# A two-layer hybrid model with MLA and GLA on one core: MLA's first steps in another order, and the GLA scan's last sums of squares on ScalarE

**Profile.** One profiled execution on the slowest core, in us unless ns is written; L12 is line 12 of the kernel. 1 busy time (PEld: TensorE's weight loads), 2 busy tenths in 40 slices (PEclk: granted clock), 3 DMA queues, 4 the chain that ended last, 5 costly groups with the idle time before them and its releaser, 6 DMA issues.

```text
span 2487.1 us, 31895 instructions
## 1 busy us (share of the span) xinstructions
PE 2383.8 (96%) x12806; PEld 1923.9 (77%) x12806; DVE 1272.8 (51%) x2606; ACT 1019.9 (41%) x1865; POOL 339.9 (14%) x410
## 2 busy tenths in 40 slices
PE   8999999999999999999999999999999999999987
PEld 7767777877777867777787877788778777788756
DVE  5464665543343545466543433543665666543585
ACT  4444323433232344433343322343555554373672
POOL 1012000100000102200100000400223425000320
PEclk9999999999999999999999999999999999999999
DMA  5212223334433222222233343321000102132111
GB/s 173 93 56 74 83 77 102 96 117 142 161 103 126 73 91 69 76 69 93 85 129 134 119 166 123 132 63 39 27 1 19 35 18 95 43 102 93 35 60 51
DMA packets 108146, 214.11 MB, mean 86 GB/s; under 512 B 11337, under 2 KB 22456, under 8 KB 107872
## 3 DMA queue, kind: packets, MB, share of 16 engines
q1 hardware_dynamic: 95936, 172.51, 20.8%
q0 software_dynamic: 12064, 39.57, 4.9%
HBM read 207.81 MB, written 4.24 MB: 85 GB/s over the span
## 4 chain that ended last, share of the span: by engine, by line
PE 82%; DVE 9%; ACT 5%; issue 2%; POOL 1%; DMA 1%; SPq 0%; DVEq 0%; ACTq 0%; POOLq 0%
PE ps L762 24%; PE ps L764 22%; PE ps L763 22%; DVE w_lo L735 2%; PE ps L2650 2%; PE ps L2671 2%; ACT w_hi L724 1%; PE ps L2072 1%; PE ps L2522 1%; PE ps L1354 1%; PE ps L1376 1%; PE ps L1727 1%; PE ps L1364 1%; PE ps L1715 1%; PE ps L919 1%
## 5 line engine op out<-in xcount | busy, mean ns | idle before, releaser
L735 DVE TENSOR_TENSOR w_lo<-w_stage,w_hi 128x1024 fp32r<-128x1024 f32 (+4 forms) x328 | 378.0, 1194 | 533.6 <-ACT w_hi L724 531.3
L724 ACT ACTIVATE w_hi<-w_stage 128x1024 fp32r<-128x1024 f32 (+4 forms) x328 | 313.5, 1005 | 449.1 <-PE ps L764 448.7
L762 PE MATMUL ps<-hx_hi,w_hi 128*128 128x512 f32 (+2 forms) x1080 | 427.9, 396 | 2.7 <-DVE hx_lo L899 2.7
L763 PE MATMUL ps<-hx_lo,w_hi 128*128 128x512 f32 (+2 forms) x1080 | 415.6, 385 | 0.0
L764 PE MATMUL ps<-hx_hi,w_lo 128*128 128x512 f32 (+2 forms) x1080 | 415.4, 385 | 0.0
L762 PEld LDWEIGHTS ps<-hx_hi,w_hi 128*128 128x128 f32 (+1 forms) x1080 | 202.2, 187 | 59.5 <-issue 19.0
L764 PEld LDWEIGHTS ps<-hx_hi,w_lo 128*128 128x128 f32 (+1 forms) x1080 | 202.1, 187 | 42.8
L763 PEld LDWEIGHTS ps<-hx_lo,w_hi 128*128 128x128 f32 (+1 forms) x1080 | 202.5, 188 | 40.8 <-issue 1.4
L762 PE MATMUL ps<-w_hi,hx_hi 128*128 128x512 f32 (+2 forms) x576 | 215.9, 375 | 0.0
L764 PE MATMUL ps<-w_hi,hx_lo 128*128 128x512 f32 (+2 forms) x576 | 208.0, 361 | 0.0
L763 PE MATMUL ps<-w_lo,hx_hi 128*128 128x512 f32 (+2 forms) x576 | 207.9, 361 | 0.0
(11 more groups left out here) (455 smaller groups left out, 4161.8 us busy)
## 6 DMA issues: line engine op xcount, KB each, us to landing
w_stage<-in_w_ff SPq DMA_DIRECT2D x64, 1024.0 KB, 5.3
w_stage<-in_w_in SPq DMA_DIRECT2D x44, 1024.0 KB, 5.0
ada_stage<-in_ada_w POOLq DMA_DIRECT2D x24, 1024.0 KB, 5.7
w_stage<-in_gla_w_in SPq DMA_DIRECT2D x12, 1024.0 KB, 5.2
w_stage<-in_w_out SPq DMA_DIRECT2D x8, 1024.0 KB, 5.1
w_stage<-in_mla_w_in SPq DMA_DIRECT2D x6, 1024.0 KB, 5.3
w_stage<-in_w_proj_att SPq DMA_DIRECT2D x4, 1024.0 KB, 5.0
w_stage<-in_w_proj_mlstm SPq DMA_DIRECT2D x4, 1024.0 KB, 5.1
```

The lines of the kernel that those rows point to most:

```text
L724: q.e.activation(hi[:, k, :], self.staged(i)[:, k, :], ACT.Copy).then_inc(*S.w_hi.of(part))
L735: q.e.tensor_tensor(lo[:, k, :], self.staged(i)[:, k, :], hi[:, k, :].bitcast(F32), ALU.subtract).then_inc(*S.w_lo.of(part))
L762: e.matmul(out, a[0], b[0], start=start, stop=False)
L763: e.matmul(out, a[0], b[1], start=False, stop=False)
```

**Old kernel.**

| what | before |
|---|---|
| time, median of 3 runs | 2488.15 us (2487.43 to 2489.4) |
| the profiled execution: its own time, its span | 2489.54 us, 2487.1 us |
| TensorE (PE) busy | 2383.8 us (96%) |
| VectorE (DVE) busy | 1272.8 us (51%) |
| ScalarE (ACT) busy | 1019.9 us (41%) |
| GpSimd (POOL) busy | 339.9 us (14%) |
| chain that ended last, by engine | PE 82%, DVE 9%, ACT 5%, issue 2% |

**Computes.**

```python
# MLA, 16 heads (q, k of 64+32, v of 64); 512 tokens of x see 768 keys, 256 tokens of the context see 256
q = (rms_norm_2(cq, q_norm_g) @ w_uq).reshape(b, n, MLA_HEADS, MLA_NOPE + MLA_ROPE)
kv = (rms_norm_2(ckv, kv_norm_g) @ w_ukv).reshape(b, n, MLA_HEADS, MLA_NOPE + MLA_V)
if rotate: q_rope = axial_rope(q_rope, row, col)
...
s = jnp.einsum('bqhrd,bkhd->bhrqk', qi, k) * scale
p = jax.nn.softmax(s, axis=-1)
return jnp.einsum('bhrqk,bkhe->bqhre', p, v)
# GLA, 4 heads, forward and backward scan over the sequence, then
o = of + flip(ob)
o = rms_norm_2(o, o_norm_g)          # needs the sum of o*o per token and head
return (o * jax.nn.silu(gate)) @ w_out
```

**Patch.** The steps at which the third query tile is turned move from s = 0 to s = 1, and its lower half likewise; the lower halves of the other tiles go one step earlier each and stand ahead of the rotation of the next tile on VectorE. The splits of the next weights move from s = 5 and 7 to s = 9 and 13. In the scan, for n of 5 to 7 (`XT` is 4) the sum of squares moves from VectorE to an activation with an accumulator on ScalarE, which waits for VectorE's addition; the PSUM bank stays taken until it is done. The first mean is taken after the last addition and waits for ScalarE's sums.

```diff
-    PRODUCT_AT, TURN_AT, COPY_AT, ROTATE_AT, LOWER_AT = {1: 3, 2: 4, 4: 5}, {0: 2, 3: 3, 5: 4, 7: 5}, {1: 3, 2: 4, 4: 5}, {2: 3, 3: 4, 5: 5}, {0: 2, 4: 3, 6: 4, 8: 5}
+    PRODUCT_AT, TURN_AT, COPY_AT, ROTATE_AT, LOWER_AT = {1: 3, 2: 4, 4: 5}, {1: 2, 3: 3, 5: 4, 7: 5}, {1: 3, 2: 4, 4: 5}, {2: 3, 3: 4, 5: 5}, {1: 2, 3: 3, 5: 4, 7: 5}
...
     # act_mla_attention
-            if s == 5 or s == 7 and g < 3:
+            if s == 9 or s == 13 and g < 3:
                 self.act_split(q)
...
     # dve_mla_attention
+            if s in self.LOWER_AT:
+                self.dve_group_turn(q, g, "uq", self.LOWER_AT[s])
             if s in self.ROTATE_AT:
                 self.dve_group_token(q, g, T + self.ROTATE_AT[s])
-            if s in self.LOWER_AT:
-                self.dve_group_turn(q, g, "uq", self.LOWER_AT[s])
             if n <= s < n + 4:
                 next(following)
-            if s == 5 or s == 7 and g < 3:
+            if s == 9 or s == 13 and g < 3:
                 self.dve_split(q)
...
+    SUMMED_ON_ACT = XT + 1
...
     # pe_scan, "out"
                 self.full[b] = [(S.o_both if d else S.o_first, (h, ch))]
+                if n >= self.SUMMED_ON_ACT:
+                    self.full[b].append((S.act, ("sum", h, ch)))
...
     # act_scan
+            elif step == "out" and n >= self.SUMMED_ON_ACT:
+                at = GH * ch + h
+                q.wait_ge(S.o_both, (h, ch))
+                q.e.activation(self.ps[:, b, GDV:2 * GDV], self.o[:, ch, h * GDV:(h + 1) * GDV], ACT.Square,
+                               accum_out=self.tiny[:, at:at + 1]).then_inc(*S.act.of(("sum", h, ch)))
...
     # dve_scan, "out" backward
-                q.e.tensor_tensor(oc, self.ps[:, b, 0:GDV], oc, ALU.add).then_inc(*S.dve.of())
-                q.wait_ge(S.dve, LAST)
-                q.e.tensor_tensor_reduce(out=self.ps[:, b, GDV:2 * GDV], in0=oc, in1=oc, scale=1.0, scalar=0.0, op0=ALU.mult, op1=ALU.add,
-                                         accum_out=self.tiny[:, GH * ch + h:GH * ch + h + 1]).then_inc(*S.o_both.of((h, ch)))
-                if (h, ch) == (GH - 1, 1):
+                if n >= self.SUMMED_ON_ACT:
+                    q.e.tensor_tensor(oc, self.ps[:, b, 0:GDV], oc, ALU.add).then_inc(*S.o_both.of((h, ch)))
+                else:
+                    q.e.tensor_tensor(oc, self.ps[:, b, 0:GDV], oc, ALU.add).then_inc(*S.dve.of())
+                    q.wait_ge(S.dve, LAST)
+                    q.e.tensor_tensor_reduce(out=self.ps[:, b, GDV:2 * GDV], in0=oc, in1=oc, scale=1.0, scalar=0.0, op0=ALU.mult, op1=ALU.add,
+                                             accum_out=self.tiny[:, GH * ch + h:GH * ch + h + 1]).then_inc(*S.o_both.of((h, ch)))
+                if (h, ch) == (GH - 1, 0):
                     self.dve_output_mean(q, 0)
...
     # dve_output_mean
                 q.wait_ge(S.o_both, (h, t))
+                if 2 * XT - 1 - t >= self.SUMMED_ON_ACT:
+                    q.wait_ge(S.act, ("sum", h, t))
```

**Estimate beforehand.** The prediction took TensorE as the bound in MLA, losing time waiting for its own transposes. From 2488 us it took 17 us for MLA and zero for the scan, giving 2471 us, range 2463 to 2482 us.

**Effect.** About level: a run takes 0.34% less time than it did.

| what | after |
|---|---|
| time, median of 8 runs | 2481.34 us (2478.72 to 2485.46) |
| before, median of 8 runs | 2489.98 us (2487.43 to 2492.5) |
| ratio to before | 0.9966, 95% interval 0.9956 to 0.9977 |
| span of the profiled execution | 2479.2 us (before 2487.1) |
| TensorE, VectorE, ScalarE busy | 2377.1, 1266.7, 1023.3 us |

The kernel is 8.5 us faster (0.0034 x 2490). 17 us were predicted, twice that; the time stands at the upper end of the predicted range of 2463 to 2482 us.

What follows compares the result with a forecast made beforehand.

Steps and rivals of the forecast that it cites:

- What bounds MLA: MLA: TensorE is the bound and loses time waiting for its own transposes of query tiles (L2522), with the clock falling behind.
- MLA's sum: MLA: 17.1 us of waits and 6 us of clock make 23 us, of which three quarters, 17 us, return.
- The cause in MLA: MLA: VectorE's weight split of 1.42 us ahead of the lower half makes the next transpose start after 2.85 us of idling.
- The scan at zero: Scan: VectorE's earlier last addition set against ScalarE's waits and the later square root and SiLU table loads; put at zero.
- VectorE's last addition 2 to 3 us sooner: Scan's end: twelve sums of 0.43 us each leave a nearly full VectorE, so its last addition comes 2 to 3 us sooner.
- ScalarE's wait in order for the additions: Scan: ScalarE now waits in order for VectorE's additions; no size of its own was given.
- The late square root: Scan's end: the first square root, with its table load of 1.28 us, and SiLU's reload fall behind the last addition.
- The sum: Whole kernel: 17 us gained in MLA and zero in the scan, 2488 less 17 gives 2471 us; chance of faster 0.90.

**Why the prediction was wrong, point by point.**

**What bounds MLA: right.** The prediction said that TensorE sets the pace there and loses time to its own transposes of query tiles, which wait for VectorE to empty their PSUM bank, and that the clock falls behind each of the long waits. With MLA's part of the change alone the kernel took 0.9942 of the time before, 14.4 us less.

**MLA's sum: nearly right as a total, wrong in its terms.** It counted 17.1 us of waits and 6 us of clock and took three quarters, 17 us. In the traces TensorE's idle time fell by 7.4 us only, and its busy time by 6.6 us, which is the clock. The clock gave what it was said to cost in full; the waits gave less than half of their 17.1. Most of the rest came back as seven waits behind the seven splits, 8.6 us in all; with the splits at their old steps and the rest of MLA's part in place it is 8.3 us.

**The cause in MLA: the wrong half of the change.** The prediction named the weight splits of 1.42 us ahead of the lower half as the pattern, and their move as the cure. With the splits moved alone the kernel gained 3.7 us (0.9985), and that as clock, for TensorE's idle time in MLA rose by 2.7 us; with the order of the first steps alone, splits unmoved, it gained 13.9 us (0.9944). Here is what stood ahead of the lower half (L2596) in the kernel before, from the timeline of VectorE and TensorE in the second group:

```profile
1859.73 0.61 PE L2522 MATMUL ps<-constant_columns,mla_token_tile 128*96 128x128 f32 x4
...
1860.75 1.75 DVE L2436 TENSOR_TENSOR axial_swapped<-mla_token_tile,constant_columns 128x32 f32<-128x32 f32 x4
1860.91 1.54 POOL L2698 TENSOR_TENSOR mla_prob<-mla_prob,tiny 128x768 f32<-128x768 f32 x1 [2.30 <-DVE tiny L2756]
1862.54 0.29 DVE L2439 TENSOR_TENSOR mla_token_tile<-mla_token_tile,constant_columns 128x128 f32<-128x128 f32 x1
1862.86 0.29 DVE L2441 TENSOR_TENSOR mla_token_tile<-mla_token_tile,axial_swapped 128x128 f32<-128x128 f32 x1
...
1864.41 0.42 DVE L2749 TENSOR_REDUCE tiny<-ps 128x1 f32<-128x256 f32 x1
...
1865.19 0.68 DVE L2596 SCALAR_TENSOR_TENSOR mla_qT_lo<-ps,mla_qT_hi 96x512 fp32r<-96x512 f32 x1
```

The tile was turned at 1859.73 us, and its lower half came 5.5 us later, behind the next tile's rotation (2.4 us), the split (1.4 us, from 1863.07) and the next step's maximum. The split was one of three things in the way, and the engine that does them in order was simply asked for the urgent one last. With the new order and the splits where they were, the same stretch reads:

```profile
1855.50 0.60 PE L2522 MATMUL ps<-constant_columns,mla_token_tile 128*96 128x128 f32 x4
...
1857.01 0.69 DVE L2596 SCALAR_TENSOR_TENSOR mla_qT_lo<-ps,mla_qT_hi 96x512 fp32r<-96x512 f32 x1
1857.62 1.20 DVE L2436 TENSOR_TENSOR axial_swapped<-mla_token_tile,constant_columns 128x32 f32<-128x32 f32 x4
1859.38 1.42 DVE L735 TENSOR_TENSOR w_lo<-w_stage,w_hi 128x768 fp32r<-128x768 f32 x2
...
1859.52 0.64 PE L2522 MATMUL ps<-constant_columns,mla_token_tile 128*96 128x128 f32 x4 [0.30 <-DVE mla_token_tile L2441]
```

The lower half comes 1.5 us behind its transposes; rotation and split follow it, and the next transposes wait 0.30 us. The lower halves' place alone is worth 8.7 us; the other 5 us came with the later turn of the third tile (each figure is good to about 3 us).

**The scan at zero: the step that failed.** The prediction had VectorE's last addition 2 to 3 us sooner, since it no longer makes the sums. It set this against the late square root and against ScalarE's wait in order for the additions, which it named without a price, and put the scan at zero. The scan's part cost 6 us: the whole change took 0.9966 of the time before, MLA's part alone 0.9942. From the start of the last transposed decayed keys (L3102) to that of the last scan product it took 26.7 us before (2392.2 to 2418.9) and 30.0 after (2377.9 to 2407.9): 3.3 us longer, not 2 to 3 shorter. One head in the trace after, VectorE and ScalarE from addition to addition:

```profile
2385.47 0.41 DVE L3422 TENSOR_TENSOR gla_o<-ps,gla_o 128x256 f32<-128x256 f32 x1
...
2385.92 0.39 ACT L3365 ACTIVATE ps<-gla_o 128x256 f32<-128x256 f32 x1 [0.53 <-DVE gla_o L3422]
...
2386.33 1.15 ACT L3343 ACTIVATE gla_v<-gla_decay_bwd,gla_reference 128x128 f32<-128x128 f32 x4
...
2387.52 0.63 DVE L3405 TENSOR_TENSOR gla_v<-gla_v,gla_q 128x256 f32<-128x256 f32 x2 [0.98 <-ACT gla_v L3343]
...
2388.08 0.53 DVE L3408 TENSOR_TENSOR gla_k<-gla_k 128x128 f32<-128x128 f32 x1
...
2388.53 0.41 DVE L3422 TENSOR_TENSOR gla_o<-ps,gla_o 128x256 f32<-128x256 f32 x1
```

The addition releases the square, the square stands ahead of the exponentials, the exponentials release the products, and the products stand ahead of the next head's addition: 3.06 us a head, a ring in which each engine waits for the other. From 2378 to 2408 us, of waits (us in total, times, longest):

```profile
ACT ps L3365 <- DVE gla_o L3422: 9.1, 8, 2.6
DVE gla_v L3405 <- ACT gla_v L3343: 3.7, 7, 1.0
```

Before, ScalarE made the exponentials without the addition, VectorE had no such wait in the scan's stretch, and a head took 2.6 to 2.8 us (additions at 2399.28, 2401.92, 2404.67 us):

```profile
2401.15 1.16 ACT L3338 ACTIVATE gla_v<-gla_decay_bwd,gla_reference 128x128 f32<-128x128 f32 x4
...
2401.92 0.41 DVE L3411 TENSOR_TENSOR gla_o<-ps,gla_o 128x256 f32<-128x256 f32 x1
```

The ring's delay also reaches TensorE. The third step after the change, from 2388.53 to the addition at 2393.80, is 5.3 us long: its transposes (L3102) waited 1.94 us for GpSimd, which waited for ScalarE, and the granted clock from 2390 to 2396 us was 0.57. With the square behind the exponentials and nothing else changed, the kernel took 0.9932 of the time before instead of 0.9966. There the same three steps between additions are 2.5, 1.9 and 3.5 us (3.1, 3.1 and 5.3 in the change; 2.6, 2.6 and 2.8 before), VectorE no longer waits for these exponentials, the stretch takes 25.0 us (2378.7 to 2403.7), and TensorE keeps its clock. The scan's stretch after, and with the square moved:

```profile
2378.00:2408.00 30.00, 24.05 (x161) 16.72 (x161) 18.87 (x61) 20.99 (x78) 5.98 (x12) 0.89 0.30 106
```

```profile
2379.00:2404.00 25.00, 21.46 (x161) 14.92 (x159) 19.05 (x60) 20.73 (x79) 5.47 (x12) 1.00 0.34 127
```

VectorE and ScalarE are busy for as long in both; it is the order that costs 5 us, 2.6 of them as clock (TensorE's busy time for the same products). The Trainium skill (Perfetto Trace Analysis, Optimizing Scalar/DVE Operations) says that work may be moved from VectorE to ScalarE where VectorE is saturated. The trace before agrees with the condition, VectorE was busy for 23.32 of 27 us there:

```profile
2392.00:2419.00 27.00, 22.96 (x168) 16.28 (x161) 23.32 (x84) 18.68 (x60) 6.10 (x13) 0.94 0.32 118
```

And the traces show that the place in ScalarE's order decides: the same offload lengthened this stretch by 3.3 us in one place and shortened it by 1.7 in the other, where the granted clock was 1.00 instead of 0.94.

**The late square root: foreseen.** Its table load of 1.28 us and SiLU's reload behind it were named as the price. From the start of the last scan product to the first output transposes it is 5.1 us instead of 3.2, and 3.2 again with the last chunk's sums back on VectorE. Another 1.2 us are lost in the output behind (64.98 us before from the first transposes to the end, 66.2 after; 65.0 with the square moved behind the exponentials). Why is open; TensorE's clock is part of it, 0.86 after and 0.89 before.

**The sum.** 17 less 0 was forecast; 14.4 less 6 was measured. The main cause of the 8.5 us is VectorE's order in MLA, by which the lower halves come before the rotation and the splits (8.7 us alone, 13.9 with the later turn of the third tile); what kept it from being 14 is the square ahead of the exponentials in the scan.

**What to carry to other kernels.**

Where an engine waits for a buffer, list everything that stands in the releasing engine's order between the buffer's being filled and its being emptied; moving the emptying forward takes away all of it, moving one of the others away only that one, which can then hold up something else where it goes (8.7 us for the lower halves alone, 3.7 for the splits alone). Before work goes to another engine in the middle of its order, look at what stands behind it there and who waits for that: an operation that closes a ring between two engines costs even if neither becomes full. And look at what a wait does to TensorE's clock: about half of MLA's gain was that.

**What the runs showed of the hardware.**

- A wait of about 3 us on TensorE cost half as much again in clock. After the 2.85 us of idling in the second group the granted clock was 0.60 over the next 4 us, 1.6 us lost, and over the whole attention 0.97 before against 1.00 after, 6.6 us of busy time for the same products. Behind four waits of 1.5 us, with the splits moved alone, it fell once: 0.74 in the 4 us from 1782 us on, and 1.00 behind the other three. A granted clock of 0.60 or 0.74 is a stretch partly at the lower of its two levels, 1.2 and 2.4 GHz.
- The first four operations of a rotation (L2436, two operands in SBUF each) took 1.75 us together where GpSimd normalised at the same time (L2698, 1.54 us from 1860.91), in all four groups before, and 0.49 us where GpSimd was idle (at 1936.51 in the third group), so the rotation ahead of the lower half was 1.3 us longer than with GpSimd idle. No run isolated this. The Trainium skill (SBUF — State Buffer, SBUF: two separate sides) says that a VectorE operation with two SBUF inputs and a GpSimd operation that reads SBUF take turns on a shared pair of ports; the trace agrees, as the last of the four, begun at 1861.04 us after GpSimd's, took 1.46 us and ended 0.05 us after GpSimd's end, where the others took 0.2 us.
- Squares on ScalarE between exponentials, behind SiLU and ahead of the square root brought no table load of their own: ScalarE makes 53 loads before and after, and in the rows above the exponentials (2386.33 us) follow the square (2385.92) without one.
